# Moving the six modulation products of a two-layer hybrid backbone to other places

## The edit

The list of groups and the three programs are rewritten. All three parts of layer 0 now stand at the head: their groups ahead of the GLA projection's, their products behind norm 0's sums. (1,0) stands where (0,1) stood. (1,1) stands between the SSD projection and the SSD gates, (1,2) between `ssd()` and the output projection. None is left in the norm before the first experts or around the Conformer norm. afac is made for both norms at once when r = 2 is there. `ssd_softplus(j)` is gone: ScalarE issues the same Exp and Ln in `ssd_gates()`, behind the whole projection. Some waits and one drain change with the order.

```diff
...
-    def mod(layer, r):
-        return [(f"mod{layer}{r}", i, 4) for i in range(2)]
-
-    g = mod(0, 0)
+    g = [(f"mod0{r}", i, 4) for r in range(3) for i in range(2)]
     g += [("gla", 8 * i, 1) for i in range(4)]
-    g += mod(0, 1)
+    g += [("mod10", i, 4) for i in range(2)]
     g += [("ssd", 8 * i, 1) for i in range(3)]
-    g += mod(0, 2)
+    g += [(f"mod1{r}", i, 4) for r in range(1, 3) for i in range(2)]
     g += [("about", 4 * i, 1) for i in range(2)]
-    g += mod(1, 0)
     g += [("moe0", i, 1) for i in range(12 * Q)]
     g += [("cd", 8 * i, 1) for i in range(7)]
-    g += mod(1, 1) + mod(1, 2)
     g += [("cdout", 4 * i, 1) for i in range(2)]
...
                     pe.wait_ge(sg("cond_ready"), 1)
-                else:
+                elif (layer, r) != (1, 0):
                     pe.wait_ge(sg("mod_row_copied"), 3 * layer + r)
...
                     pe.wait_ge(sg("norm_ms"), 1)
-                else:
+                elif (layer, r) != (1, 0):
                     pe.wait_ge(sg("mod_added"), 3 * layer + r)
-                    if r == 0:
-                        pe.wait_ge(sg("norm_ms"), 2)
                 for q in range(4):
...
                 pe.wait_ge(sg("gate_cums"), 1)
-                pe.wait_ge(sg("proj_evacuated"), len(PLAN["gla"]) + len(PLAN["ssd"]))
                 for t in range(NT):
...
             norm(0, T)
-            modulation(0, 0)
+            for r in range(3):
+                modulation(0, r)
             project(PLAN["gla"], gates=gla_gate, ready=0)
...
             pe.wait_ge(sg("head_mixed"), GH)
-            modulation(0, 1)
+            modulation(1, 0)
             project(PLAN["ssd"])
+            modulation(1, 1)
             ssd_gates()
-            modulation(0, 2)
             ssd()
+            modulation(1, 2)
             pe.wait_ge(sg("ssd_mixed"), 2)
...
             norm(1, T)
-            modulation(1, 0)
             pe.wait_ge(sg("h_ready"), 2 * KD)
...
             project(PLAN["cd"], ready=2 * KD)
-            modulation(1, 1)
             conformer_norm()
-            modulation(1, 2)
             gdn_gates()
...
                     act.wait_ge(sg("mod_turned"), 3 * layer + r)
-                act.drain()
                 A_(mrow[:, :], ps[6][:, :], ACT.Copy).then_inc(sg("mod_row_copied"), 1)
...
                 if i == 0:
-                    modulation(0, 0)
+                    for r in range(3):
+                        modulation(0, r)
                 if layer is None:
                     return
-                act.wait_ge(sg("afac_ready"), 2 * layer + which + 1)
+                act.wait_ge(sg("afac_ready"), layer + 1)
                 for k in range(KD):
...
-            def project(made, dest, conv_bias=None, gates=False, between=None):
+            def project(made, dest, conv_bias=None, gates=False):
                 def kq_squares(p):
...
                         kq_squares(made[j - 4])
-                    if between is not None:
-                        between(j)
                 if waiting is not None:
...
-            def ssd_softplus(j):
-
-                if j == 13:
-                    act.wait_ge(sg("sp_abs"), 1)
-                    A_(alog_e[64:128, :], cols[64:128, COL_AT["ssd_alog"]:COL_AT["ssd_alog"] + 1], ACT.Exp)
-                    A_(sp_u[64:128, :], sp_u[64:128, :], ACT.Exp, scale=-1.0).then_inc(sg("sp_u"), 1)
-                if j == 14:
-                    act.wait_ge(sg("sp_w"), 1)
-                    A_(sp_l[64:128, :], sp_w[64:128, :], ACT.Ln).then_inc(sg("sp_ln"), 1)
-
             def ssd_gates():
+
+                act.wait_ge(sg("sp_abs"), 1)
+                A_(sp_u[64:128, :], sp_u[64:128, :], ACT.Exp, scale=-1.0).then_inc(sg("sp_u"), 1)
+                A_(alog_e[64:128, :], cols[64:128, COL_AT["ssd_alog"]:COL_AT["ssd_alog"] + 1], ACT.Exp)
+                act.wait_ge(sg("sp_w"), 1)
+                A_(sp_l[64:128, :], sp_w[64:128, :], ACT.Ln).then_inc(sg("sp_ln"), 1)
+                modulation(1, 1)
                 act.wait_ge(sg("gate_gap"), 1)
...
                 A_(dtw[:, :, :], dtw[:, :, :], ACT.Exp).then_inc(sg("gate_exps"), 1)
-                modulation(0, 2)
...
             gla()
-            modulation(0, 1)
+            modulation(1, 0)
             act.wait_ge(sg("conv_pads"), 1)
-            project(PLAN["ssd"], dest, ssd_conv_bias, between=ssd_softplus)
+            project(PLAN["ssd"], dest, ssd_conv_bias)
             ssd_gates()
             ssd()
+            modulation(1, 2)
             act.wait_ge(sg("ssd_mixed"), 2)
...
             norm(1, 0, 1, T)
-            modulation(1, 0)
             route(0, (0, 1))
...
             project(PLAN["cd"], dest, lambda p: 0.0)
-            modulation(1, 1)
             conformer_norm()
-            modulation(1, 2)
             gdn_gates()
...
                 dve.drain().then_inc(sg("mod_added"), 1)
-                if r != 1:
-                    w = r // 2
-                    sc = modT[:, layer, 6 * w + 2:6 * w + 4, :, :].rearrange("p a b s -> p (a b) s")
-                    g = col("norm1" if w == 0 else "norm2", 8 * layer, 8).unsqueeze(2).broadcast_to([P, KD, 2])
-                    V.scalar_tensor_tensor(afac[:, layer, w, :, :], sc, 1.0, g, ALU.add, ALU.mult).then_inc(sg("afac_ready"), 1)
+                if r == 2:
+                    for w in range(2):
+                        sc = modT[:, layer, 6 * w + 2:6 * w + 4, :, :].rearrange("p a b s -> p (a b) s")
+                        g = col("norm1" if w == 0 else "norm2", 8 * layer, 8).unsqueeze(2).broadcast_to([P, KD, 2])
+                        last = V.scalar_tensor_tensor(afac[:, layer, w, :, :], sc, 1.0, g, ALU.add, ALU.mult)
+                    last.then_inc(sg("afac_ready"), 1)
...
                 dve.drain().then_inc(sg("conf_ready"), 1)
-                modulation(1, 1)
                 dve.wait_ge(sg("conf_sums"), 1)
...
                 last.then_inc(sg("gate_cums"), 1)
+                modulation(1, 1)
                 dve.wait_ge(sg("gate_cums_turned"), 1)
...
                 dve.drain()
-                modulation(0, 2)
...
             norm(0, T)
-            modulation(0, 0)
+            for r in range(3):
+                modulation(0, r)
             project(PLAN["gla"], dest, gates=True)
             gla()
-            modulation(0, 1)
+            modulation(1, 0)
             V.memset(cpad[:, :, :, 0:1], 0.0)
...
             ssd()
+            modulation(1, 2)
             out_projection(0, (0, 1), "ab_bout")
             norm(1, T)
-            modulation(1, 0)
             route(0, (0, 1))
...
             conformer_norm()
-            modulation(1, 2)
             gdn_gates()
```

## The computation

```
sh1, sc1, g1, sh2, sc2, g2 = split(silu(c) @ mod_w[i] + mod_b[i], 6)       # latent tokens; c_ctx for context
h = modulate(rmsnorm(x, norm1_g[i]), sh1, sc1)                             # h * (1 + scale) + shift
layer 0 mixer: [bidirectional GLA | bidirectional Mamba-2 SSD], one input projection, one output projection
layer 1 mixer: [Conformer convolution | bidirectional Gated DeltaNet]
x = x + g1 * mixer(h)
h = modulate(rmsnorm(x, norm2_g[i]), sh2, sc2)
x = x + g2 * expert_choice_swiglu(h)                                       # 16 experts, 32 tokens each
output: rmsnorm(x, final_norm_g), latent tokens only
```

## Where the time went without the edit

| | before |
|---|---|
| median of three runs | 2523.66 us (2522.32 to 2528.07) |
| profiled execution | 2522.32 us, span 2520.6 us |
| mean granted TensorE clock | 0.912 of full |
| TensorE busy | 2014.2 us (80%) |
| VectorE busy | 777.9 us (31%) |
| ScalarE busy | 516.4 us (20%) |
| GpSimd busy | 190.4 us (8%) |
| DMA moved | 527.07 MB, mean 209 GB/s |
| line 390, modulation products | 49.8 us busy in 384 records |

### One profiled run, no edit

The page is one execution under the profiler, slowest core; times in us unless marked ns, Lnnn a source line. Parts: engine busy times, 40 slices in busy tenths (PEclk is TensorE's granted clock), DMA queues, the critical chain, the costliest instruction groups (busy, mean ns, idle before and its releaser), DMA issues.

```text
span 2520.6 us, 31202 instructions
## 1 busy us (share of the span) xinstructions
PE 2014.2 (80%) x12656; PEld 1055.6 (42%) x12656; DVE 777.9 (31%) x1454; ACT 516.4 (20%) x1051; POOL 190.4 (8%) x230
## 2 busy tenths in 40 slices
PE   6998879977798788888887999959997865656655
PEld 2444634444343523232323666537876731212211
DVE  2123633267502201010102577656774110000001
ACT  2333312222202101010102333254441110000000
POOL 0000000032000000000002100015441000000000
PEclk9999989999998799999999999979997967888887
DMA  9013021240014298989898130550001349999995
GB/s 372 17 67 134 0 100 67 78 189 1 34 67 175 101 431 345 432 345 432 351 425 369 67 126 17 184 217 2 2 2 68 135 175 431 433 432 430 431 433 251
DMA packets 57497, 527.07 MB, mean 209 GB/s; under 512 B 2848, under 2 KB 4128, under 8 KB 43040
## 3 DMA queue, kind: packets, MB, share of 16 engines
q1 hardware_dynamic: 55760, 522.55, 49.9%
q10 hardware_dynamic: 1616, 2.76, 0.3%
HBM read 524.26 MB, written 1.05 MB: 208 GB/s over the span
## 4 chain that ended last, share of the span: by engine, by line
PE 55%; DMA 25%; DVE 9%; issue 4%; ACT 3%; DVEq 2%; SPq 1%; PEldq 0%; ACTq 0%; PEld 0%; POOLq 0%; POOL 0%
DMA ring<-in_moe_w 24%; PE bank L439 21%; PE bank L891 11%; PE bank L820 7%; PE bank L876 2%; DVE ring L1598 2%; PE bank L544 1%; PE bank L650 1%; PE bank L627 1%; SPq L288 1%; PE bank L412 1%; DVE x L1960 1%; DMA ring<-in_ab_w 1%; PE bank L937 1%; PE bank L831 1%
## 5 line engine op out<-in xcount | busy, mean ns | idle before, releaser
L439 PE MATMUL bank<-hT,ring 128*128 128x512 f32 (+1 forms) x1504 | 549.3, 522 | 12.3 <-ACT hT L1015 6.9
L891 PE MATMUL bank<-ring,xgs 128*32 128x512 f32 x3072 | 388.8, 663 | 139.7 <-DMA ring<-in_moe_w 130.8
L439 PEld LDWEIGHTS bank<-hT,ring 128*128 128x128 f32 x1504 | 283.2, 191 | 257.2 <-issue 240.5
L891 PE MATMUL bank<-ring,hT 128*32 128x512 f32 x1536 | 210.6, 706 | 94.2 <-DMA ring<-in_moe_w 94.2
L891 PEld LDWEIGHTS bank<-ring,xgs 128*32 128x32 f32 x3072 | 104.2, 120 | 412.7 <-issue 249.4
L1787 DVE TENSOR_TENSOR hT<-sils,bank 128x512 f32<-128x512 f32 x24 | 15.8, 686 | 599.2 <-PEq L919 599.2
L891 PEld LDWEIGHTS bank<-ring,hT 128*32 128x32 f32 x1536 | 53.4, 126 | 245.6 <-issue 127.3
L1793 DVE SCALAR_TENSOR_TENSOR x<-bank,modT,x 128x256 f32<-128x256 f32 x96 | 42.5, 481 | 321.0 <-PE bank L937 321.0
L1451 DVE SCALAR_TENSOR_TENSOR x<-gluR,cols,x 128x256 f32<-128x256 f32 x240 | 116.1, 484 | 15.9 <-issue 0.4
L1255 ACT ACTIVATE sils<-bank 128x512 f32<-128x512 f32 x24 | 13.5, 596 | 330.5 <-PEq L912 330.4
L876 PE MATMUL bank<-pick,htok 128*128 x384 | 53.7, 309 | 21.7 <-issue 17.0
(11 more groups left out here) (440 smaller groups left out, 2460.8 us busy)
## 6 DMA issues: line engine op xcount, KB each, us to landing
ring<-in_moe_w SPq DMA_DIRECT2D x96, 4096.0 KB, 21.8
ring<-in_mod_w SPq DMA_DIRECT2D x48, 1024.0 KB, 11.7
ring<-in_cd_w SPq DMA_DIRECT2D x6, 4096.0 KB, 17.8
ring<-in_ab_w SPq DMA_DIRECT2D x5, 4096.0 KB, 21.7
ring<-in_ab_wo SPq DMA_DIRECT2D x2, 4096.0 KB, 15.8
ring<-in_cd_wo SPq DMA_DIRECT2D x2, 4096.0 KB, 22.0
x<-in_xT SPq DMA_DIRECT2D x1, 2048.0 KB, 10.8
ring<-in_ab_w SPq DMA_DIRECT2D x1, 2048.0 KB, 15.7
```

The lines of the kernel that those rows point to most:

```text
L439: last = mm(ps[p["no"] % 4][:, p["c0"]:T], w[:, k, :], hT[:, k, p["c0"]:T], start=(k == 0), stop=(k == KD - 1))
L891: last = mm(ps[banks + s][32 * j:32 * j + 32, :], lhs[s][:, 4 * kh + k, 32 * j:32 * j + 32], w[:, j, k, :], start=(kh == 0 and k == 0), st ...
```

## Measured

The edit cost 1.6% of the run time.

The median of four runs is 2565.3 us (2564.6 to 2569.6) against 2525.0 us (2522.3 to 2528.1) of the kernel before on the same chip. The ratio is 1.0163 [1.0145, 1.018], so the change costs about 40 us. 2562 was forecast.

What follows compares the result with a forecast made beforehand. TensorE carries 55% of the chain and DMA 25%, with the opening 44 us a pure load. Terms 43.4 + 9.4 + 0 - 2.0 - 10.7 = +40.1 us on 2522.32 gave 2562.4, kept as 2562, range 2553 to 2573.

Steps and rivals of the forecast that it cites:

- Part 1: Head: 16.78 MB more weights pass ahead of the first projection group at 387 GB/s, +43.4 us.
- Part 2: Slot after GLA: one modulation replaces another of the same 64 matmul records, 0 us.
- Part 3: SSD gates: late softplus starts the transposes 13.0 us later, partly given back by the modulation that leaves; net +9.4 us.
- Gain 5.1: SSD gates: 5.1 us given back, from transposes to first state product, because modulation(0,2) no longer stands there.
- Part 4: Gated norm after SSD: modulation(1,2) delays the output projection by 1.4 to 3.1 us, against a 1.7 us restart saved; taken as 0.
- Part 5: Norm before routing: routing matmuls no longer wait behind the mrow copy and transposes, -2.0 us.
- Part 6: Conformer norm: two modulations leave it, so sums start earlier and ScalarE is held less, -10.7 us.
- Expert stages: nothing: Expert stages keep instructions and ring position, no change; a length change over 3 us would show the prediction wrong.
- rival (c): First expert stage requests two more groups earlier and ends 45 us sooner, kernel 2517 us; chance 0.02.
- Rival (a): SSD gates: softplus stays hidden, transposes start near 501.5 and a 5.1 us gain remains, kernel 2548 us; chance 0.05.
- (b): Conformer norm: gains don't come because something else, such as the last convolution on VectorE, ends there; 2573 us, chance 0.08.
- (d): Head costs only what TensorE needs because loads overlap better, kernel near 2525 to 2545 us; chance 0.02.

Runs made afterwards that it cites:

- The quarter of the bytes: Changed kernel, loads of (0,1) and (0,2) cut to a quarter of their bytes, same instruction counts, output not the model's: 2547.8 us, run again 2544.7 us.
- two parts at the head: Kernel before with (0,1) and (0,2) at the head, none behind GLA or in the gates, softplus still between z tiles: 2555.4 us, ratio 1.0127.
- the repeat: The changed kernel run once more without an edit: 2565.0 us, ratio to the kernel before 1.0155.
- the late softplus alone: Kernel before with only the softplus Exp and Ln issued behind the last z tile: 2540.0 us, ratio 1.0061.
- one part at the head: Kernel before with only modulation (0,1) moved from behind GLA to the head: 2536.5 us, ratio 1.0046.
- softplus early: Changed kernel with the softplus back between the z tiles: 2557.3 us, ratio to the kernel before 1.0132.

## Afterwards

### Why the prediction came out as it did

The sum, +40.1, met the difference of the medians, +40.3. That it met it to 0.2 us is luck: the interval of the ratio reaches from 37 to 45 us, and the terms, as the trace has them, add up to 41.3 (43.8 + 10.7 - 1.3 - 2.0 - 9.9). Parts 1, 3, 5 and 6 had the right mechanism; the gates came out dearer than said and the gated norm cheaper, and these two misses cancelled.

**Part 1, the head: right.** 43.8 us for 43.4, at 382 to 391 GB/s without a gap. By the 358 GB/s of the Trainium skill ("DMA: Bandwidth & Descriptors", Specifications) it would have been 46.9, an estimate; the trace decides for the measured rate. The quarter of the bytes shows that bytes are the cause.

**Part 2, the slot behind GLA: nothing, as said**, within the scatter of the GLA stretch (295 to 299 us over seven traces).

**Part 3, the gates: the mechanism right, the net term mis-sized.** The transposes moved by 13.0 us, to the tenth of the forecast, with 5.10 us of idle time for "almost 5". The net was +10.7 for +9.4. The step that failed is "the first row is ready at 12.6 us in both kernels", and with it the "Gain 5.1" of the modulation that leaves, which was 3.6 (two parts at the head): GpSimd's skip product had been counted at 7.66 us and takes 8.55 once VectorE's products stand beside it, and the sums behind it wait for a second row. The restart cost 1.3 by the slow transposes (1.5 said), which ran at a granted clock of 0.50. 13.0 - 3.6 + 1.3 = 10.7, near the upper end that the forecast had kept for just this contention.

**Part 4, the gated norm: -1.3 for 0.** From the last sum (723.83) to L812 are 8.65 us, against 7.67 before: +1.0, where 1.4 to 3.1 were named; a modulation of 10.3 us less the wait of 7.67 is 2.7, so the 3.1 was too high from the start. The first 128 matmuls of the output projection, which no longer restart from idle, take 55.17 us at a clock of 1.00 for 57.43 at 0.96: -2.3, where 1.7 was named. The cost was put too high and the return too low, and the sum fell below the lower end of -0.5.

**Part 5, norm 1: right at -2.0,** though the trace shows -3.7. The 2.0 are there (L823 directly behind the activations). The other 1.7 are the norm's 16 sums, which take 7.13 us (clock 1.00) or 8.83 (clock 0.81) after the same idle time in different runs. The two executions with a quarter of the bytes, of one kernel, have both:

```profile
816.85 7.13 PE L406 MATMUL bank<-hT,ones 128*128 128x512 f32 x16 [2.94 <-ACT hT L992]
```

```profile
821.70 8.83 PE L406 MATMUL bank<-hT,ones 128*128 128x512 f32 x16 [2.94 <-ACT hT L992]
```

Of the eleven traces seven show 7.13 and four, that of before among them, 8.83.

**Part 6, the Conformer: right.** -9.9 for -10.7 in the trace, -9.2 by the means of eleven traces. Start earlier by 6.6 (6.8 said); slow restart 2.15 (1.4 said, for which the prediction names no row); copy and table load 5.4 (5.3 said).

**"Expert stages: nothing".** The first came out 3.9 us longer in this trace, over the 3 us that I had named as a sign of error; the repeat gives 1.7. Together with 1.8 in GLA and 1.3 in the first 32 projection matmuls, less 1.7 in the sums of norm 1, that is 5.3 of the 6 us by which the two traces differ more than the medians. Why the expert stage is longer stays open. The gain of rival (c) did not come: 389 GB/s against 390. The ring was full already, so two groups requested earlier had nowhere to go. Rival (a) falls with the late softplus alone (+14.6 us), (b) with the 9.2 us of the Conformer table, (d) with one part at the head (22 us) and the quarter of the bytes.

One sum of the range is off: its lower terms add up to 34.1, and 33 is written. Nothing hangs on it.

### What to carry to other kernels

A load moved ahead of the first work costs its bytes at the measured rate of the queue, as long as the arithmetic on it is shorter (here products of 5.1 to 6.5 us for each 10.9 us of load); a load moved behind it is free only if the ring has a slot at that time, so the requests must be counted slot by slot. A small step of an in-order engine that feeds a long chain elsewhere belongs between the tiles, not behind them. The best places for a product whose weights are there are waits that the trace already shows on TensorE (11.65 us inside GLA, 7.67 us in front of the output projection), and filling them also spares the slow restart.

### What the runs showed of the hardware that I had not expected

- A short idle time has a price behind it, and the price is the granted clock. It has two levels, 1.2 and 2.4 GHz (0.50 and 1.00 in the rows); I read a figure between them as a stretch with some of both. The same work in pairs:

| work | idle before | took | granted clock |
|---|---|---|---|
| transposes and sums of the gates, changed kernel | 5.10 us | 2.82 us | 0.50 |
| the same, softplus early | none | 1.53 us | 1.00 |
| 16 Conformer sums, changed kernel | 3.16 us | 5.87 us | 0.63 |
| the same, before | none | 3.72 us | 1.00 |

- The price of a restart is not fixed. After 2.94 us of idle time the same 16 products of norm 1 took 7.13 us at a clock of 1.00 in seven traces and 8.83 at 0.81 in four, and two executions of one kernel differ in it. The modulation behind GLA, after 1.50 us, took 8.64 us (0.81) in one trace of the changed kernel and 7.07 (1.00) in the other. Single profiles of this kernel therefore differ by a few microseconds that no edit explains.
- VectorE and GpSimd slow each other. Three VectorE products 128x512 took 5.66 us beside GpSimd's skip product; two took 1.55 once it was over. GpSimd's own four instructions took 8.55 us in the six traces where these products stand beside them and 7.66 in the five where they don't.
